# A fused gated-mixer layer on eight cores: weights of the pooling branch by row halves, the second token block by pairs, the sample rows finished inside the merge, a third product buffer

## The chip, the cores and the metric

The kernel runs on the eight NeuronCores of one Trainium2 chip as one program. Core c computes prompt c of eight (2048 tokens by 1024 features) and 16 of the 128 one-token samples; nothing is exchanged between cores. The metric is device time in microseconds (us) of the slowest core.

## The reference, cut to what matters

```python
mod = silu(c) @ w_ada + b_ada; shift, scale, gate = split(mod, 3)
h = rmsnorm(x, norm_gain) * (1 + scale) + shift
a, ga, u, v, gb, ma, mb = split(h @ w_in)          # 512 x5, 1024 x2 columns
ya = pool_mixer(a) * silu(ga)       # trailing means over 2/4/8/16 tokens, minus a, per-group 128x128 map
yb = gelu(u) * (tril(W_s) @ layernorm(gelu(v)) + b) * silu(gb)     # chunks of 128 tokens
merged = sigmoid(ma) * (ya @ w_branch_a) + sigmoid(mb) * (yb @ w_branch_b)
x = x + gate * (merged @ w_out)
y = rmsnorm(x, final_gain)
```

Outputs are y for prompts and samples, and small state tensors (last pooling inputs, normalised v rows).

## The kernel before, in words

One list, `order`, names stages; each engine's program walks it and emits its own part of every stage, so the list fixes each engine's queue, and semaphores tie them. Activations are feature-major in bf16: `hT[128, 8, 16 + 2048]` holds 8 groups (k) of 128 features by 16 sample columns and 2048 prompt columns, in four blocks b of 512 tokens (four token tiles t).

**Opening.** SyncE issues every load of x in `order`, without waits: tiles 0 to 3 and the sample's, then the f32 weights of a (`wa_f`, two column halves of [128, 8, 256], 1 KB rows in HBM), then tiles 4 to 15. GpSimd issues the cast loads (f32 in HBM to bf16) of the other weights, first `scale0` and `scale1`. For a tile, ScalarE squares it (`X`, L570), GpSimd takes the root (L923, L925), VectorE scales it into one of eight buffers `xn` (L729), TensorE transposes it (`T`, L395), and VectorE copies four tiles' transposes to hT (`E`, L769, four copies of 128x1024). TensorE's `warm` multiplies an identity into a bank nobody reads. `mod scale` gives the factor s1; ScalarE (L576) and VectorE (L750) multiply `wa_f` by s1 into the bf16 weights of a (`wa`). `a g b` (L433) is 8 matmuls of 512 columns for group g of block b, evicted by ScalarE (L591). The shift is added later (`R`).

**PSUM.** Every stage of TensorE takes its bank by one counter, round robin over the eight banks; before it writes, it waits for whatever reads the bank's last content:

```python
j = n_bank[0] % 8; n_bank[0] += 1
if held[j]:
    pe.wait_ge(s(held[j][0]), at(*held[j]))
```

**Middle.** v (L454), then u, gb, ga (all `feature_major`, L372) over five pieces of 412 or 414 columns. VectorE does the pooling mixer in 16 steps (`sum` L688 and L702, `mix` L711) put between the pieces of u and of ga by `steps.pop(0)`, and the spatial gate (`sgu`, L842, L847).

**Merge.** Two halves of four feature groups i by five pieces p: per (i, p) TensorE does ma, mb (L372), ba (L515), bb (L520); ScalarE two sigmoids (L645, L647), VectorE two products (L865, L868), GpSimd the sum `mergedT` (L986). `between` puts other work behind a merge step: the gate's rows, the sample's output rows (`out rows`, L535, L889), and `gated w k` (L882), in which VectorE multiplies the f32 rows k of w_out (`w_f32`, four rows at a time, in ring slots 1 and 2) by the broadcast gate into the bf16 weights.

**Output.** `outs` lists tiles 8 to 15, SAMPLE, 0 to 7. Per tile and half (512 columns) TensorE does 8 matmuls (L543); VectorE adds x (L900) and multiplies by the broadcast row final_gain (`fg_bc`) into `xg` (L906; two buffers, so it waits for the y of two tiles before); when both halves are in, ScalarE squares the tile (L663), takes the square root (L667), VectorE the reciprocal (`root2`, L911), ScalarE writes y = xg * r (`fin`, L675), and SyncE stores it. In `order` a tile's root2 and fin stand between the halves of the next tile, for the last tile before both of its halves. The last tile is squared in two halves (L655). SyncE loads `fg_bc`, the sample's x and x of tiles 0 to 7 (`xlo`) after the last merge matmul; the sample's slot uses no matmul: VectorE adds gate * out to x (L688) and goes on as for a tile, with 16 partitions.

## Time and profile before

| what | value |
|---|---|
| time, median of 3 runs | 443.12 us (442.48 to 443.83) |
| the profiled execution | 443.4 us, span of its slowest core (core 6) 441.8 us |
| spans of cores 0 to 7 | 439.0, 439.0, 441.0, 438.5, 440.7, 440.3, 441.8, 438.5 us |
| mean granted TensorE clock of the cores | 0.980 to 0.989 |
| busy on core 6 | PE 403.1 us (91%), DVE 235.9 (53%), ACT 183.4 (42%), POOL 109.0 (25%) |
| chain that ended last | PE 79%, DVE 6%, SP's queue 6%, DMA 3%, the rest 6% |

A profile gives one execution on its slowest core: start and duration of each instruction, what it waited for (the releaser), and the clock that TensorE was granted. Times are us from the first instruction of the core. The execution is 1.6 us longer than its slowest core's span.

### The profile page before, as it was taken

To read this page: it belongs to the slowest core of one execution; us is meant where nothing else is said; L and a number is where in the kernel's file an instruction comes from. 1 tells how busy PE (TensorE), PEld (TensorE's weight loads), DVE (VectorE), ACT (ScalarE), POOL (GpSimd) and SP (SyncE) were. 2 spreads that over 40 slices of the span, in tenths; PEclk is the share of its full clock that TensorE was granted. 3 is DMA by queue.
4 is the path that set the end of the run, shared out by engine and by line. 5 is a ranking of instruction groups with operands and counts; after the bars stand their busy time and mean duration, and the time that the engine had idled before them with its cause. 6 is when DMAs were issued, how large, how long until landed. Compare 5 with 4: busy or idle time off the path is not lost.

```text
span 441.8 us, 7342 instructions; the slowest of 8 cores (438.5 to 441.8 us)
## 1 busy us (share of the span) xinstructions
PE 403.1 (91%) x2393; PEld 217.0 (49%) x2408; DVE 235.9 (53%) x415; ACT 183.4 (42%) x326; POOL 109.0 (25%) x144
## 2 busy tenths in 40 slices
PE   0277899999999999999999999999999999999990
PEld 0243465445555665555555555554555555444440
DVE  0252564567899797743232332322337465487894
ACT  0618735887533333333222222221112222188785
POOL 1312540166400863200312212231213223000000
...
DMA packets 29342, 51.13 MB, mean 116 GB/s; under 512 B 1551, under 2 KB 20487, under 8 KB 29289
## 3 DMA queue, kind: packets, MB, share of 16 engines
...
## 4 chain that ended last, share of the span: by engine, by line
PE 79%; DVE 6%; SPq 6%; DMA 3%; issue 2%; ACT 2%; POOL 1%; DVEq 0%; ACTq 0%; POOLq 0%
PE pbk L372 38%; PE pbk L543 11%; PE pbk L515 6%; PE pbk L520 6%; PE pbk L454 6%; PE pbk L433 5%; DMA xin<-xp 3%; SPq L1002 3%; SPq L994 3%; DVE psw L702 2%; DVE apool L711 1%; PE pbk L395 1%; PE pbk L527 1%; PE pbk L535 1%; PE pbk L502 1%
## 5 line engine op out<-in xcount | busy, mean ns | idle before, releaser
L986 POOL TENSOR_TENSOR mergedT<-sma,smb 128x412 bf16<-128x412 bf16 (+1 forms) x40 | 41.0, 1026 | 148.4 <-DVE smb L868 148.4
L865 DVE TENSOR_TENSOR sma<-pbk,sma 128x412 bf16<-128x412 f32 (+1 forms) x40 | 23.5, 588 | 100.4 <-PE pbk L515 100.4
L372 PE MATMUL pbk<-hT,w_ma 128*128 128x412 bf16 (+1 forms) x320 | 62.4, 338 | 0.0
L372 PE MATMUL pbk<-hT,w_mb 128*128 128x412 bf16 (+1 forms) x320 | 62.4, 338 | 0.0
L645 ACT ACTIVATE sma<-pbk 128x412 bf16<-128x412 f32 (+1 forms) x40 | 20.6, 514 | 97.8 <-PE pbk L372 97.8
L543 PE MATMUL pbk<-w_out,mergedT 128*128 128x512 bf16 x250 | 54.9, 379 | 0.3
L372 PEld LDWEIGHTS pbk<-hT,w_ma 128*128 128x128 bf16 x320 | 31.0, 97 | 25.2 <-issue 0.9
L372 PEld LDWEIGHTS pbk<-hT,w_mb 128*128 128x128 bf16 x320 | 31.2, 97 | 24.7
L543 PEld LDWEIGHTS pbk<-w_out,mergedT 128*128 128x128 bf16 x256 | 25.0, 98 | 30.1
L515 PE MATMUL pbk<-sga,w_bab 128*128 128x412 bf16 (+1 forms) x160 | 34.5, 338 | 0.0
L520 PE MATMUL pbk<-ug,w_bab 128*128 128x412 bf16 (+1 forms) x160 | 34.4, 338 | 0.0
L647 ACT ACTIVATE smb<-pbk 128x412 bf16<-128x412 f32 (+1 forms) x40 | 20.6, 514 | 32.4 <-PE pbk L372 32.4
L433 PE MATMUL pbk<-hT,w_a 128*128 128x512 bf16 x123 | 30.9, 413 | 3.0 <-DVE w_a L750 1.5
L395 PE MATMUL pbk<-ident_b,xn 128*128 128x128 bf16 x128 | 10.8, 247 | 23.8 <-DVE xn L729 23.7
L372 PE MATMUL pbk<-hT,w_ga 128*128 128x412 bf16 (+1 forms) x160 | 31.2, 338 | 0.0
L372 PE MATMUL pbk<-hT,w_gb 128*128 128x412 bf16 (+1 forms) x160 | 30.1, 338 | 0.0
L372 PE MATMUL pbk<-hT,w_u 128*128 128x412 bf16 (+1 forms) x160 | 28.8, 338 | 0.0
L978 POOL TENSOR_TENSOR ug<-ug,sgb 128x412 bf16<-128x412 bf16 (+1 forms) x20 | 19.8, 1005 | 35.0 <-DVE ug L836 29.3
L454 PE MATMUL pbk<-w_v,hT 128*128 128x512 bf16 (+1 forms) x118 | 26.1, 379 | 0.1
L868 DVE TENSOR_TENSOR smb<-pbk,smb 128x412 bf16<-128x412 f32 (+1 forms) x40 | 23.5, 587 | 4.6 <-PE pbk L520 0.5
L433 PEld LDWEIGHTS pbk<-hT,w_a 128*128 128x128 bf16 x128 | 13.1, 104 | 19.2 <-issue 7.6
L395 PEld LDWEIGHTS pbk<-ident_b,xn 128*128 128x128 bf16 x128 | 9.0, 110 | 25.8 <-issue 25.3
...
## 6 DMA issues: line engine op xcount, KB each, us to landing
...
```

The lines of the kernel that those rows point to most:

```text
L372: ins = e.matmul(bk[:, 0:c1 - c0], w[:, k, j * 128:(j + 1) * 128], hT[:, k, c0:c1], start=k == 0, stop=k == 7)
L395: ins = e.transpose(views[k // 2][:, c0:c0 + 128], xn[x_order.index(t) % 8][:, k * 128:(k + 1) * 128], ident_b[:, :])
L433: ins = e.matmul(bk[:, :], slot_of["a"][:, k, g * 128:(g + 1) * 128], hT[:, k, NS + b * 512:NS + (b + 1) * 512], start=k == 0, stop=k == 7)
L454: ins = e.matmul(bk[0:P, :], hT[:, k, columns(t)], slot_of["v"][:, k, :], start=k == 0, stop=k == 7)
L515: ins = e.matmul(bk[:, 0:c1 - c0], w[:, 0, c, j * 128:(j + 1) * 128], sga[:, c, c0:c1], start=c == 0, stop=c == 3)
L520: ins = e.matmul(bk[:, 0:c1 - c0], w[:, 1, c, j * 128:(j + 1) * 128], ug[:, c, c0:c1], start=c == 0, stop=c == 3)
L543: ins = e.matmul(bk[:, :], mergedT[:, k, columns(t)], slot_of[f"out{hh}"][:, k, :], start=k == 0, stop=k == 7)
L645: e.activation(sma[n % 3][:, 0:w], bk[:, 0:w], AF.Sigmoid).then_inc(s("sma"), up("sma", (i, p)))
L647: e.activation(smb[n % 3][:, 0:w], bk[:, 0:w], AF.Sigmoid).then_inc(s("smb"), up("smb", (i, p)))
L865: e.tensor_tensor(sma[n % 3][:, 0:w], bk[:, 0:w], sma[n % 3][:, 0:w], ALU.mult).then_inc(s("t1"), up("t1", (i, p)))
L868: e.tensor_tensor(smb[n % 3][:, 0:w], bk[:, 0:w], smb[n % 3][:, 0:w], ALU.mult).then_inc(s("t2"), up("t2", (i, p)))
L986: e.tensor_tensor(mergedT[:, i, c0:c1], sma[n][:, 0:c1 - c0], smb[n][:, 0:c1 - c0], ALU.add).then_inc(s("merged"), up("merged", (i, p)))
```

## The change

- **a's weights.** `wa_f` is one tile [128, 8, 512]; the two loads bring row halves (k 0 to 3, then k 4 to 7; 2 KB rows in HBM) instead of column halves; the scaling is 4 + 4 instructions of 512 columns instead of 8 + 8 of 256. Block 0's matmuls go k 0 to 3 for all four groups, then k 4 to 7.
- **Block 1 by pairs.** T and E of block 1 are done for tiles 4 and 5, then for 6 and 7, in two banks each; a's matmuls of block 1 have 256 columns, 32 for each pair. Eight warming matmuls stand ahead of the first pair. The order of X on ScalarE among the evictions changes with it.
- **Pooling steps.** 10 instead of 12 in u's stage, 6 instead of 4 in ga's.
- **Sample in the merge.** `fg_bc` and the sample's x are loaded over `w_f32`'s rows once `gated w 5` has read them, and the sample's add, product, squares, root and output are stages `sample` after merge (6, 4) and `sample fin` after (7, 4); the root is GpSimd's. SAMPLE leaves `outs`.
- **Three buffers xg**, so that a product waits for the y of three tiles before.

```diff
-             + [sb("xouts", [NS, D], F32, O_SGA + 8192)])
+             + [sb("xouts", [NS, D], F32, O_RING + SLOT + 4096)])
...
-    wa_f = [sb(f"wa_f{i}", [128, 8, 256], F32, O_C + i * 8192) for i in range(2)]
+    wa_f = sb("wa_f", [128, 8, 512], F32, O_C)
...
-    fg_bc = sb("fg_bc", [128, D], F32, O_UG)
-    xg = [sb(f"xg{i}", [128, D], F32, O_UG + 8192 + i * 4096) for i in range(2)]
-    jk = sb("jk", [128, D], BF16, O_UG + 4096)
+    fg_bc = sb("fg_bc", [128, D], F32, O_RING + SLOT)
+    xg = [sb(f"xg{i}", [128, D], F32, O_UG + i * 4096) for i in range(3)]
+    xg_s = gate_s[0:NS, :]
+    jk = sb("jk", [128, D], BF16, O_UG + 12288)
+    jk_s = sb("jk_s", [NS, 512], BF16, O_TEMP + 13184)
...
-               (4, 4): [("gated w", 6)], (5, 4): [("gated w", 7)]}
+               (4, 4): [("out", "fg"), ("gated w", 6)], (5, 4): [("gated w", 7)], (6, 4): [("sample",)], (7, 4): [("sample", "fin")]}
...
-    order += [("T", 0), ("T", "s"), ("warm", 10), ("E", 0), ("E", "s"), ("mod", "scale", 0), ("mod", "scale", 1), ("wa", 0), ("wa", 1)]
+    order += [("T", 0), ("T", "s"), ("warm", 10, 0), ("E", 0), ("E", "s"), ("mod", "scale", 0), ("mod", "scale", 1), ("wa", 0)]
+    order += [("a", g, 0, 0) for g in range(4)] + [("wa", 1)]
...
-    order += [("a", 0, 0), ("X", 6), ("a", 1, 0), ("X", 7)] + pair(6) + [("W", "shift0"), ("W", "shift1"), ("W", "v")]
-    order += [("a", 2, 0), ("a", 3, 0), ("T", 1), ("E", 1)]
+    order += [("X", 4), ("X", 5)] + pair(4) + [("a", 0, 0, 1), ("a", 1, 0, 1), ("X", 6), ("a", 2, 0, 1), ("a", 3, 0, 1), ("X", 7)]
+    order += [("warm", 8, 1), ("T", 1, 0), ("E", 1, 0)] + pair(6) + [("W", "shift0"), ("W", "shift1"), ("W", "v")]
+    order += [("a", g, 1, 0) for g in range(4)] + [("T", 1, 1), ("E", 1, 1)]
     order += [("X", 8), ("X", 9)] + pair(8) + [("X", 10), ("X", 11)] + pair(10)
-    order += [("a", 0, 1), ("X", 12), ("X", 13)] + pair(12) + [("a", 1, 1), ("X", 14), ("X", 15)] + [("a", 2, 1), ("T", 2), ("E", 2), ("a", 3, 1)]
+    order += [("a", 0, 1, 1), ("X", 12), ("X", 13)] + pair(12) + [("a", 1, 1, 1), ("X", 14), ("X", 15)]
+    order += [("a", 2, 1, 1), ("T", 2), ("E", 2), ("a", 3, 1, 1)]
...
-            order += [("u", g, p)] + ([steps.pop(0)] if len(steps) > 4 else [])
+            order += [("u", g, p)] + ([steps.pop(0)] if len(steps) > 6 else [])
...
-    outs = [8, 9, 10, 11, 12, 13, 14, 15, SAMPLE, 0, 1, 2, 3, 4, 5, 6, 7]
+    outs = [8, 9, 10, 11, 12, 13, 14, 15, 0, 1, 2, 3, 4, 5, 6, 7]
...
+            elif stage == "T" and at_[0] == 1:
+                pair = at_[1]
+                views = [bank(("T", 1, pair, q), "xh", (1, pair, q))[:, :].bitcast(BF16) for q in range(2)]
+                for i in range(2):
+                    t = 4 + 2 * pair + i
+                    pe.wait_ge(s("xn"), at("xn", t))
+                    for k in range(8):
+                        c0 = (k % 4) * 256 + i * 128
+                        ins = e.transpose(views[k // 4][:, c0:c0 + 128], xn[x_order.index(t) % 8][:, k * 128:(k + 1) * 128], ident_b[:, :])
+                    ins.then_inc(s("xT"), up("xT", t))
...
+                g, b, *part = at_
+                bk = bank_of["a", g, b] if part == [1] else bank(("a", g, b), "a", (g, b))
+                ks = range(4 * part[0], 4 * part[0] + 4) if b == 0 else range(8)
+                r0, r1 = (256 * part[0], 256 * part[0] + 256) if b == 1 else (0, 512)
+                c0 = NS + b * 512
+                for k in ks:
+                    pe.wait_ge(s("xh"), at("xh", (1, part[0], k // 4) if b == 1 else (b, k // 2)))
+                    pe.wait_ge(s("waD" if k % 2 == 0 else "waA"), at("waD" if k % 2 == 0 else "waA", k))
+                    ins = e.matmul(bk[:, r0:r1], slot_of["a"][:, k, g * 128:(g + 1) * 128], hT[:, k, c0 + r0:c0 + r1],
                                    start=k == 0, stop=k == 7)
-                ins.then_inc(s("bank"), up("bank", ("a", g, b)))
+                if part != [0]:
+                    ins.then_inc(s("bank"), up("bank", ("a", g, b)))
...
+                act.wait_ge(s("s1"), at("s1", half))
+                for k in (4 * half + 1, 4 * half + 3):
+                    e.activation(slot_of["a"][:, k, :], wa_f[:, k, :], AF.Copy, scale=s1[:, k, 16:17]).then_inc(s("waA"), up("waA", k))
...
+            elif stage == "sample" and not at_:
+                act.wait_ge(s("x_new_s"), at("x_new_s", 0))
+                for hh in range(2):
+                    half = slice(hh * 512, (hh + 1) * 512)
+                    e.activation(jk_s[:, :], x_out[SAMPLE][:, half], AF.Square, scale=D ** -0.5, accum_out=ss_s[:, hh:hh + 1]).then_inc(
+                        s("yy_s"), up("yy_s", hh))
+                    act.wait_ge(s("yy_s"), at("yy_s", hh))
+            elif stage == "sample":
+                act.wait_ge(s("r2_s"), at("r2_s", SAMPLE))
+                act.wait_ge(s("xg_s"), at("xg_s", 0))
+                e.activation(x_out[SAMPLE][:, :], xg_s, AF.Copy, scale=r2[0:NS, SAMPLE:SAMPLE + 1]).then_inc(s("y_s"), up("y_s", 0))
...
+                dve.wait_ge(s("s1"), at("s1", half))
+                for k in (4 * half, 4 * half + 2):
+                    e.tensor_scalar(slot_of["a"][:, k, :], wa_f[:, k, :], s1[:, k, 16:17], None, ALU.mult).then_inc(s("waD"), up("waD", k))
...
+            elif stage == "E" and at_[0] == 1:
+                pair = at_[1]
+                c0 = NS + 512 + 256 * pair
+                dve.wait_ge(s("xT"), at("xT", 5 + 2 * pair))
+                for q in range(2):
+                    view = bank_of["T", 1, pair, q][:, :].bitcast(BF16).rearrange("p (k c) -> p k c", c=256)
+                    e.tensor_copy(hT[:, 4 * q:4 * q + 4, c0:c0 + 256], view).then_inc(s("xh"), up("xh", (1, pair, q)))
...
+            elif stage == "sample" and not at_:
+                dve.wait_ge(s(f"d_xr{SAMPLE}"), 16)
+                dve.wait_ge(s("gated"), at("gated", 1))
+                add(x_out[SAMPLE][:, :], x_out[SAMPLE][:, :], gate_s[0:NS, :]).then_inc(s("x_new_s"), up("x_new_s", 0))
+                dve.wait_ge(s("d_fg"), 16)
+                dve.wait_ge(s("x_new_s"), at("x_new_s", 0))
...
+                if n > 2:
+                    dve.wait_ge(s("y"), at("y", outs[n - 3]))
+                e.tensor_tensor(xg[n % 3][:, half], x_out[t][:, half], fg_bc[:, half], ALU.mult).then_inc(s("xg"), up("xg", (t, hh)))
...
+            elif stage == "sample" and not at_:
+                pool.wait_ge(s("yy_s"), at("yy_s", 1))
+                e.tensor_tensor(ss2[0:NS, SAMPLE:SAMPLE + 1], ss_s[:, 0:1], ss_s[:, 1:2], ALU.add).then_inc(s("ss_s"), up("ss_s", 0))
+                pool.wait_ge(s("ss_s"), at("ss_s", 0))
+                root(r2[0:NS, SAMPLE:SAMPLE + 1], ss2[0:NS, SAMPLE:SAMPLE + 1], NS, "r2_s", [SAMPLE])
...
+                        e.dma_start(out=wa_f[:, 4 * half:4 * half + 4, :], in_=w_from["a"][:, 4 * half:4 * half + 4, :]).then_inc(
...
+            elif stage == "out" and at_[0] == "fg":
+                sp.wait_ge(s("w_gated"), at("w_gated", (5, 1)))
+                e.dma_start(out=fg_bc[:, :], in_=fg_row.partition_broadcast(128)).then_inc(s("d_fg"), up("d_fg", 0, 16))
+                e.dma_start(out=x_out[SAMPLE][:, :], in_=xs).then_inc(s(f"d_xr{SAMPLE}"), up(f"d_xr{SAMPLE}", 0, 16))
+            elif stage == "sample" and at_:
+                sp.wait_ge(s("y_s"), at("y_s", 0))
+                e.dma_start(out=ys, in_=x_out[SAMPLE][:, :]).then_inc(s(f"d_y{SAMPLE}"), up(f"d_y{SAMPLE}", 0, 16))
             elif stage == "out" and at_ == [8, 0]:
                 sp.wait_ge(s("bank"), at("bank", ("bb", 7, 4)))
-                e.dma_start(out=fg_bc[:, :], in_=fg_row.partition_broadcast(128)).then_inc(s("d_fg"), up("d_fg", 0, 16))
-                for t in (SAMPLE, 0, 1, 2, 3, 4, 5, 6, 7):
+                for t in range(8):
```

## Rows read from the trace of the kernel before

**Rows 1.** Timeline from 374 us, core 6: start, duration, engine, line, form, [idle before, releaser].

```profile
376.35 55.20 PE L543 MATMUL pbk<-w_out,mergedT 128*128 128x512 bf16 x250
...
376.38 0.35 SPq L1048 DMA_DIRECT2D fg_bc<-fg_row  x1
...
378.13 0.69 DVE L900 TENSOR_TENSOR xhi<-pbk,xhi 128x512 f32<-128x512 f32 x1 [0.91 <-PE pbk L543]
...
383.27 0.69 DVE L906 TENSOR_TENSOR xg<-xhi,fg_bc 128x512 f32<-128x512 f32 x1 [4.44 <-DMA fg_bc<-fg_row]
```

**Rows 2.** Timeline, later in the output stage: one tile's cycle, then the sample's slot.

```profile
387.57 0.16 DVE L911 RECIPROCAL r<-r 128x1 f32<-128x1 f32 x1 [0.82 <-ACT r L667]
...
388.94 1.04 ACT L663 ACTIVATE jk<-xhi 128x1024 bf16<-128x1024 f32 x1
...
391.93 1.04 ACT L663 ACTIVATE jk<-xhi 128x1024 bf16<-128x1024 f32 x1
...
408.60 1.21 DVE L688 SCALAR_TENSOR_TENSOR xouts<-xouts,gate_s 16x1024 f32<-16x1024 f32 x1
```

**Rows 3.** Timeline of the last two tiles, core 6.

```profile
432.49 1.04 ACT L663 ACTIVATE jk<-xlo 128x1024 bf16<-128x1024 f32 x1
...
434.28 0.69 DVE L900 TENSOR_TENSOR xlo<-pbk,xlo 128x512 f32<-128x512 f32 x1
...
435.76 0.68 DVE L900 TENSOR_TENSOR xlo<-pbk,xlo 128x512 f32<-128x512 f32 x1
...
437.93 0.16 DVE L911 RECIPROCAL r<-r 128x1 f32<-128x1 f32 x1 [0.70 <-ACT r L667]
```

**Rows 4.** Timeline, end of the merge stage, core 6.

```profile
360.26 2.05 DVE L882 TENSOR_TENSOR w_out<-w_f,gateB 128x512 bf16<-128x512 f32 x2
...
372.29 0.59 DVE L868 TENSOR_TENSOR smb<-pbk,smb 128x412 bf16<-128x412 f32 x1
...
375.00 0.51 ACT L647 ACTIVATE smb<-pbk 128x412 bf16<-128x412 f32 x1 [0.82 <-PE pbk L372]
```

**Rows 5.** Timeline at the end of the u stage, core 6.

```profile
136.81 1.22 DVE L711 SCALAR_TENSOR_TENSOR apool<-apool,psw 128x1024 bf16<-128x1024 bf16 x1
...
138.94 0.24 PE L482 MATMUL pbk<-Dg,vns 16*128 16x16 bf16 x4 [0.91 <-DVE s_mid L842]
```

**Rows 6.** Timeline of TensorE in the opening, core 6.

```profile
40.24 1.27 PE L395 MATMUL pbk<-ident_b,xn 128*128 128x128 bf16 x16
...
44.54 0.61 PE L395 MATMUL pbk<-ident_b,xn 128*128 128x128 bf16 x8 [3.02 <-DVE xn L729]
...
47.84 7.16 PE L433 MATMUL pbk<-hT,w_a 128*128 128x512 bf16 x23 [1.32 <-DVE hT L769]
...
54.84 1.95 PE L395 MATMUL pbk<-ident_b,xn 128*128 128x128 bf16 x32
...
61.81 1.95 PE L395 MATMUL pbk<-ident_b,xn 128*128 128x128 bf16 x32
```

**Rows 7.** Timeline of ScalarE in the opening, core 6.

```profile
56.59 1.06 ACT L570 ACTIVATE xn<-xhi 128x1024 bf16<-128x1024 f32 x1 [1.23 <-DMA xhi<-xp]
...
57.65 0.58 ACT L591 ACTIVATE apool<-pbk 128x512 bf16<-128x512 f32 x1
```

**Rows 8.** Core 0: TensorE and then ScalarE, same columns.

```profile
60.13 1.95 PE L395 MATMUL pbk<-ident_b,xn 128*128 128x128 bf16 x32
...
56.37 1.06 ACT L570 ACTIVATE xn<-xhi 128x1024 bf16<-128x1024 f32 x1 [1.55 <-DMA xhi<-xp]
```

**Rows 9.** Busy time in stretches, core 6; the last three columns: granted clock, DMA share, GB/s.

```profile
44.50:47.80 3.30, 1.62 (x16) 1.37 (x18) 2.04 (x3) 2.56 (x7) 3.08 (x6) 0.59 1.00 340
47.80:52.00 4.20, 4.16 (x10) 1.43 (x10) 4.05 (x7) 1.91 (x4) 1.98 (x3) 0.51 1.05 281
```

**Rows 10.** DMA queues from 18 to 22 us, core 6: packets, MB, share of 16 engines.

```profile
q0 software_dynamic: 270, 0.54, 83.2%
q1 hardware_dynamic: 265, 0.21, 23.8%
```

More of the change, by code:

```diff
@@ L318, in emit @@
             order += before + [("out", t, 0), ("out", t, 1)]
-        elif t == SAMPLE:
-            order += before + [("out", t, 1)]
         else:
@@ L536, in pe_program @@
                     ins.then_inc(s("bank"), up("bank", ("out", SAMPLE, hh)))
-            elif stage == "out" and at_[0] != SAMPLE:
+            elif stage == "out" and at_[0] != "fg":
                 t, hh = at_
@@ L585, in act_program @@
                         s("rA"), up("rA", (b, k)))
-            elif stage == "a" and at_[0] != "s":
-                g, b = at_
+            elif stage == "a" and at_[0] != "s" and at_[2:] != [0]:
+                g, b = at_[:2]
                 bk = full(("a", g, b))
@@ L647, in act_program @@
                 e.activation(smb[n % 3][:, 0:w], bk[:, 0:w], AF.Sigmoid).then_inc(s("smb"), up("smb", (i, p)))
-            elif stage == "out" and at_[0] != "rows":
+            elif stage == "sample" and not at_:
[9 more added lines that the diff above has]
+                e.activation(x_out[SAMPLE][:, :], xg_s, AF.Copy, scale=r2[0:NS, SAMPLE:SAMPLE + 1]).then_inc(s("y_s"), up("y_s", 0))
+            elif stage == "out" and at_[0] not in ("rows", "fg"):
                 t, hh = at_
@@ L674, in act_program @@
                 act.wait_ge(s("xg"), at("xg", (t, 1)))
-                e.activation(x_out[t][0:P, half], xg[outs.index(t) % 2][0:P, half], AF.Copy, scale=r2[0:P, t:t + 1]).then_inc(
+                e.activation(x_out[t][0:P, half], xg[outs.index(t) % 3][0:P, half], AF.Copy, scale=r2[0:P, t:t + 1]).then_inc(
                     s("y"), up("y", t))
@@ L1052, in sp_program @@
                 t = at_[0]
-                out = ys if t == SAMPLE else yp[t * 128:(t + 1) * 128, :]
+                out = yp[t * 128:(t + 1) * 128, :]
                 if t == outs[-1]:
```

49 lines of the change are left out of this document (14 added, 35 removed).

## The prediction, made before the changed kernel ran

> **What bounds the kernel.** I read the page first: TensorE is busy for 91% of the span and the chain of waits runs through it for 79%, so a gain must come from a place where TensorE waits or from the end, where the other engines work after it. The waits and the timelines show three such places, all touched by the change. The spans of the cores differ by 3.3 us, and this comes from the opening: behind it every core does the same work.
>
> *The end.* TensorE writes 32 half tiles in 55.20 us, 1.725 us each, and VectorE takes the first at 378.13 [rows 1]. So half tile n (0 to 31) can be taken from 378.13 + 1.725 n, the last at 431.6. It is taken at 435.76 and the span ends at 441.8 [rows 3]. The lag arises twice: the first product waits 4.44 us for fg_bc [rows 1], and the sample's slot costs VectorE and ScalarE a tile's cycle without a matmul behind it. The cycle of the two engines is 2.99 us a tile (from Square to Square, 388.94 to 391.93 [rows 2]), TensorE's is 3.45; the lag heals by only 0.46 us a tile.
>
> *The u stage.* The pooling steps keep VectorE past TensorE's pace. TensorE stands 0.91 us for it before the sample's gate matmul [rows 5].
>
> *The opening.* TensorE has finished tiles 4 and 5 at 41.5, waits 3.02 us for tile 6 and 1.32 us for the copy to hT, then runs at a low clock: granted 0.59 and 0.51 of full in 44.5 to 52.0, that is mostly at 1.2 instead of 2.4 GHz, after those idle stretches [rows 6, 9]. 24 matmuls take 7.0 us there (47.84 to 54.84) where 24 at full clock take 5.2.
>
> **The end, worked out.** What the change leaves there is 16 tiles at TensorE's pace. Tile 6's first half (n = 28) comes at 426.43, its second at 428.15. ScalarE's Square of tile 6 can't start before 428.15 + 0.69 (add) + 0.1 = 428.9; but it also stands behind the Copy of tile 5, whose reciprocal is queued on VectorE behind add and product of tile 6's first half (1.48 us, as 434.28 to 435.76 [rows 3]): 427.91, and from a reciprocal to the next Square it takes 1.37 (387.57 to 388.94 [rows 2]): 429.28. The trace has it at 432.49 [rows 3], so 3.2 us later. From there the chain stays as it is: reciprocal of 6, add (7, 0), add (7, 1) at 435.76 - 3.2 = 432.6, after the bank (431.6), then 6.0 us to the end of the span. The end gains 3.2. Bounds: nothing if the lag comes back from another source, and 435.76 - 431.6 = 4.2 if only the last bank counted. I take 3.2. The third buffer xg costs and gives nothing: in this rhythm the y of two tiles before is done more than 1 us before the product wants its buffer.
>
> **The sample in the merge.** It issues two loads on SP, VectorE's add and product (1.21 us each for 16 rows [rows 2]), two Squares of 512 columns and a Copy on ScalarE, three small operations on GpSimd, one store. The loads can go when gated w 5 is done, 362.3 [rows 4]. fg_bc landed 6.9 us after its issue when x followed it in the queue (about 376.4 to 383.27 [rows 1]), so it is there by 369.2; VectorE wants it after merge (6, 4), at 372.9 [rows 4]. VectorE is then free until the products of merge (7, 4) at about 376.1; 2.5 us fit. ScalarE's two Squares, each no more than the 1.04 us of 1024 columns [rows 2], run from 374.1 to 376.2 at most, so the second sigmoid of merge (7, 4) comes up to 1.7 us late (it stood at 375.00 [rows 4]) and its products up to 1 us. Queued behind are only mergedT (7, 4), read from tile 12 on (the ninth half tile, 14 us later), and two banks, wanted again from the fifth half tile on. SP, which waits for y_s until about 378.5, issues the xlo loads 1.3 us later than now; they are wanted from 405. Cost zero; without this cover, up to the 2.5 us.
>
> **Pooling steps.** Two mixes of 1.22 us and small parts [rows 5] leave u's stage: the 0.91 us wait goes. In ga's stage they delay the last mix by two mixes and two slots' products, some 3.8 us by estimate; TensorE runs up to four slots (eight banks, two a slot) ahead of VectorE there before it must wait, and GpSimd's load of bab0, which waits for the last mix, is wanted only in the merge, more than ten slots on. Gain 0.9; bounds 0.9 and, should ga's stage give it back by one mix, -0.3.
>
> **The opening, worked out.** By TensorE's work alone the change gives much: from 40.2, 8 warming matmuls (1.7), the first pair's transposes (1.0), the copy (1.1), 32 matmuls of half width (3.45), transposes 1.0, copy 1.1, matmuls 3.45, T 2 (1.95), eight a matmuls twice (3.45): T 3 could start at 58.4 instead of 61.81 [rows 6]. T 3's last tile is ready only at about 60.8, since x of tile 15 arrives at 56.5 [rows 7]; that leaves at most 2.4 us.
>
> But the banks shift. Counting `bank` calls: before, T 2 took banks 3 to 6 and a (0, 2), a (1, 2) took 0 and 1, last held by a (0, 1) and a (1, 1). Now T 2 takes 5, 6, 7, 0, the last two held by a (0, 1) and a (1, 1), and a (0, 2) takes bank 1, held by a (2, 1). ScalarE evicts a (1, 1) behind X 12 and X 13, and a (2, 1) behind X 15. X 15 waits for DMA until 56.59, and the eviction behind it runs from 57.65 for 0.58 [rows 7]. So a (0, 2) can't start before 58.4, and T 3 not before 58.4 + 3.45 = 61.8: where it starts now. On core 6 everything won ahead is lost in this new wait: zero. On other cores the same rule (X 15 + 5.2) gives a loss where T 3 starts earlier now: core 0 has X 15 at 56.37 and T 3 at 60.13 [rows 8], so 1.5 us later, but its span is 2.8 us shorter. The slowest core decides: 0. Bounds: -2.4, and the loss by the clock below.
>
> *a's weights.* Doubling the rows changes no byte. Software queue (scale1) and hardware queue share the engines by turns, 270 records against 265, of 197 and 57 ns (0.832 and 0.238 x 16 engines x 4 us, divided) [rows 10]. With rows twice as long a hardware turn is at most 57 ns longer; in these 4 us there are 17 turns (270 / 16), with a few behind them some 1.2 us that scale1 lands later, and the first a matmuls move by 0 to 1.2. On core 6 the warming matmuls hide part, and all of it lies ahead of the new wait: 0.
>
> The Trainium skill (DMA: Bandwidth & Descriptors, Queues, rings and completion order) says that an engine drains a whole packet of typically 9 to 17 descriptors from one queue before it switches; by that the row length would not shift the shares and scale1 would land as now. Either way the sum has 0 for it.
>
> **Sum.** Span 441.8 - 3.2 - 0.9 + 0 = 437.7, with 1.6 around it 439.3 against the profiled 443.4. The median is 0.3 below the profiled run: 439.0.
>
> **Rivals.**
> 1. *The clock falls in the new gaps.* TensorE now waits about 1.6 us ahead of T 2 and 1.9 us ahead of a (0, 2), and it does so right before the part that counts. Before, the clock fell after waits of 3.0 and 1.3 us. One fall cost 1.8 us of the a matmuls (7.0 - 5.2); at most it costs half of its 6.8 us (the stretches of [rows 9], weighted by how far the clock was down), 3.4. For it: the gaps; against it: each gap is shorter. Then 439.0 + 1.8 to 3.4 = 440.8 to 442.4.
> 2. *The opening gains.* x of tile 15 or its eviction comes earlier, because longer rows move better or the pairs free ScalarE sooner: up to 2.4 more, 436.6. Against it: DMA is full throughout (share 1.0 [rows 9]) and its bytes are the same.
> 3. *The end keeps its lag* because VectorE's and ScalarE's cycle isn't shorter than TensorE's when all run abreast, or the row comes late: the 3.2 stay, 442.2, no change that can be told.
> 4. *Slower.* The chopped opening keeps the clock at half from the first pair to T 3: three half-width groups, T 2 and the two groups of block 2 take twice their time, about 9 us more, 448. It decides from a loss of 5.5 us, that is 11 us of half clock on the path; the trace shows 6.8 us.
>
> **Chances.** Forecast 0.52 (438 to 440); rival 1 0.22, rival 2 0.12, rival 3 0.09, rival 4 0.05. The range 436.4 to 442.1 takes in the first three and little of rival 3. The likeliest case's own range is 438.0 to 440.2. About 0.3% (1.3 us) is all that a measurement can tell from no change: faster 0.85, same 0.10, slower 0.05.
>
> **What would show it.** The first product follows the first add by 0.8 us, and Square to Square is 3.45 us in the output stage with ScalarE waiting for VectorE; the last add starts about 1 us after its bank. TensorE doesn't wait before the sample's gate matmul in the u stage. In the opening, TensorE waits for an eviction by ScalarE before a (0, 2), and T 3 starts 5.2 us after X 15 on every core. If T 3 starts well before that, my count of banks is wrong; if the granted clock drops after 52 us, rival 1 holds; if VectorE's adds in the output stage still lag the matmuls, the end is wrong.

## The result, and the profile after

The changed kernel takes 440.3 us (median) against 443.1 before: ratio 0.9940, 95% interval 0.9924 to 0.9956, a gain of 2.8 us where 4.1 were forecast (439.0). It is inside the range 436.4 to 442.1, and at the edge of the forecast case's own 438.0 to 440.2. Measured once more, beside the last three kernels below, it took 439.8 against 443.0, ratio 0.9923 (0.9903 to 0.9943), a gain of 3.2. Executions in which one die ran disturbed, tens of us longer, are left out of every number here.

The time is that of the slowest of eight cores, and which one that is changes from execution to execution. So I use a second figure as well: the span averaged over all cores and all executions of a kernel (below, the mean core span). It scatters less, by 0.1 to 0.4 us from execution to execution. It goes from 439.5 to 437.2.

The profiled executions split into four stretches, read from the timelines of every core (start of the last transpose of T 3, the transposes of token block 3; first output matmul; last reciprocal; end of the span):

| us | before, core 6 | after, core 4 | difference | before, mean of 8 | after, mean of 8 | difference |
|---|---|---|---|---|---|---|
| to the last transpose of T 3 | 63.5 | 64.1 | +0.5 | 62.6 | 63.1 | +0.5 |
| to the first output matmul | 312.8 | 311.8 | -1.0 | 312.7 | 311.7 | -1.0 |
| to the last reciprocal | 61.6 | 58.4 | -3.2 | 60.4 | 58.6 | -1.8 |
| to the end | 3.9 | 4.1 | +0.3 | 4.3 | 4.0 | -0.3 |
| span | 441.8 | 438.4 | -3.4 | 439.9 | 437.2 | -2.6 |

So the pooling steps gave what was forecast, on every core. The end gave it on the core that was read, and little more than half of it on the mean core. The opening, which had 0, cost half a microsecond. (Differences are taken before rounding.)

**The end after.** Timeline of the changed kernel's slowest core, in the output stage and at its last tile (start, duration, engine, line, form, idle time before and its releaser):

```profile
375.87 55.20 PE L564 MATMUL pbk<-w_out,mergedT 128*128 128x512 bf16 x250
...
377.65 0.69 DVE L940 TENSOR_TENSOR xhi<-pbk,xhi 128x512 f32<-128x512 f32 x1 [0.33 <-PE pbk L564]
378.45 0.69 DVE L945 TENSOR_TENSOR xg<-xhi,fg_bc 128x512 f32<-128x512 f32 x1
...
387.44 1.04 ACT L694 ACTIVATE jk<-xhi 128x1024 bf16<-128x1024 f32 x1
...
390.85 1.04 ACT L694 ACTIVATE jk<-xhi 128x1024 bf16<-128x1024 f32 x1
391.47 0.69 DVE L940 TENSOR_TENSOR xhi<-pbk,xhi 128x512 f32<-128x512 f32 x1 [0.24 <-PE pbk L564]
...
432.10 0.68 DVE L940 TENSOR_TENSOR xlo<-pbk,xlo 128x512 f32<-128x512 f32 x1
...
434.27 0.17 DVE L950 RECIPROCAL r<-r 128x1 f32<-128x1 f32 x1 [0.69 <-ACT r L698]
```

The first product follows its add by 0.8 us [rows 1: 5.1]; Square to Square is 3.41 [rows 2: 2.99], TensorE's pace; VectorE's adds wait for TensorE. The last add stood 59.41 after the first output matmul [rows 1, 3], now 56.23: 3.2 less, the forecast's number.

**The sample in the merge**, same core:

```profile
361.90 0.35 SPq L1093 DMA_DIRECT2D fg_bc<-fg_row  x1
...
372.32 1.20 DVE L719 SCALAR_TENSOR_TENSOR xouts<-xouts,gate_s 16x1024 f32<-16x1024 f32 x1
...
373.63 1.80 DVE L933 TENSOR_TENSOR gate_s<-xouts,fg_bc 16x1024 f32<-16x1024 f32 x1
...
375.63 0.51 ACT L665 ACTIVATE sma<-pbk 128x412 bf16<-128x412 f32 x1 [0.20 <-ACT jk_s L672]
...
378.61 4.96 SPq L1101 DMA_DIRECT2D xlo<-xp  x8
```

It runs where the forecast put it. The product took 1.80 where 1.21 was taken from the nearest row; the sigmoids of merge (7, 4) come late (the first 0.24 before the first output matmul, where the second had stood 1.35 before it [rows 4, 1]), and VectorE reaches the first output bank at 377.65, 1.78 after the first output matmul, as it did before [rows 1]. Nothing waits for it: cost zero.

**The u stage**, same core: TensorE goes from one group to the next where it had stood 0.91 us [rows 5].

```profile
138.50 0.25 PE L503 MATMUL pbk<-Dg,vns 16*128 16x16 bf16 x4
138.69 2.63 PE L377 MATMUL pbk<-hT,w_gb 128*128 128x414 bf16 x14
```

Between 64 and 370 us TensorE waits 0.9 to 1.0 us on each core before, all of it here, and not at all after: ga's stage gives nothing back.

**The opening after.** TensorE, then ScalarE, then VectorE of core 4:

```profile
28.77 1.76 PE L431 MATMUL pbk<-cT,w_scale 128*128 128x17 bf16 x64 [1.55 <-DMA w_scale<-w_ada]
32.16 9.43 PE L453 MATMUL pbk<-hT,w_a 128*128 128x512 bf16 x31 [1.63 <-DVE w_a L781]
41.43 1.89 PE L417 MATMUL pbk<-w_scale,ident_b 128*128 128x512 bf16 x8
...
45.15 3.81 PE L453 MATMUL pbk<-hT,w_a 128*128 128x256 bf16 x32 [0.94 <-DVE hT L800]
...
50.81 2.94 PE L453 MATMUL pbk<-hT,w_a 128*128 128x256 bf16 x24 [0.94 <-DVE hT L800]
55.50 1.95 PE L411 MATMUL pbk<-ident_b,xn 128*128 128x128 bf16 x32 [1.76 <-ACT apool L611]
...
58.61 3.90 PE L453 MATMUL pbk<-hT,w_a 128*128 128x512 bf16 x15 [0.28 <-issue]
62.34 1.95 PE L411 MATMUL pbk<-ident_b,xn 128*128 128x128 bf16 x32
```

```profile
52.10 0.60 ACT L611 ACTIVATE apool<-pbk 128x512 bf16<-128x512 f32 x1 [4.24 <-PE pbk L453]
52.59 1.05 ACT L591 ACTIVATE xn<-xhi 128x1024 bf16<-128x1024 f32 x1
...
56.18 1.05 ACT L591 ACTIVATE xn<-xhi 128x1024 bf16<-128x1024 f32 x1
```

```profile
56.06 1.42 DVE L760 TENSOR_SCALAR xn<-xhi,rr 128x1024 bf16<-128x1024 f32 x2 [2.16 <-POOL rr L964]
57.56 2.48 DVE L806 COPY hT<-pbk 128x1024 bf16<-128x1024 bf16 x4
```

A bank wait is there, but one step earlier than the prediction put it: T 2 waits 1.76 us for ScalarE's eviction of a (1, 1), on all eight cores. The wait that it announced, ahead of a (0, 2), is not there on this core (58.61: 0.28 us, and for no eviction); only core 5 has it (1.43 us). And X 15 (56.18) doesn't wait for DMA as it did [rows 7]; it waits for its turn on ScalarE, which had stood idle 4.24 us until TensorE gave it a (0, 1). T 3 was to start 5.2 us after X 15 on every core; it starts 5.3 after it on cores 2 and 5, and 6.1 to 6.2 on the other six. From the start of the eight warming matmuls to T 2 it is 14.07 or 14.08 us on all eight cores, and from T 2 to T 3 6.84 on those six: a chain that starts at TensorE. The granted clock is at full from 40 us on, where it had been near half in 44 to 52 us [rows 9].

### The profile page after: what moved, and what is told of

Its sections match the earlier page's. It is cut to its first block, busy times and chain, and to the rows that moved or that the text cites. A ratio compares the mean times of both kernels' runs of the same rounds, so it can differ in the third digit from the quotient of the medians.

```text
span 438.4 us, 7415 instructions; the slowest of 8 cores (435.3 to 438.4 us)
## 1 busy us (share of the span) xinstructions
PE 404.5 (92%) x2434; PEld 220.1 (50%) x2448; DVE 235.4 (54%) x410; ACT 182.2 (42%) x323; POOL 108.3 (25%) x147
## 4 chain that ended last, share of the span: by engine, by line
PE 89%; DMA 6%; ACT 2%; issue 1%; DVE 1%; POOL 0%; ACTq 0%; DVEq 0%; POOLq 0%
PE pbk L377 45%; PE pbk L564 11%; PE pbk L453 7%; PE pbk L541 6%; PE pbk L536 6%; DMA w_scale<-w_ada 6%; PE pbk L475 6%; PE pbk L411 1%; PE pbk L511 1%; PE pbk L548 1%; PE pbk L556 1%; PE pbk L523 1%; PE pbk L464 1%; PE pbk L431 1%; ACT xlo L706 0%
## 5 line engine op out<-in xcount | busy, mean ns | idle before, releaser
L1026 POOL TENSOR_TENSOR mergedT<-sma,smb 128x412 bf16<-128x412 bf16 (+1 forms) x40 | 41.9, 1047 | 141.9 <-DVE smb L905 141.9
L377 PE MATMUL pbk<-hT,w_ma 128*128 128x412 bf16 (+1 forms) x320 | 62.4, 338 | 0.0
L377 PE MATMUL pbk<-hT,w_mb 128*128 128x412 bf16 (+1 forms) x320 | 62.4, 337 | 0.0
L453 PE MATMUL pbk<-hT,w_a 128*128 128x512 bf16 (+1 forms) x156 | 31.5, 355 | 3.9 <-DVE hT L800 1.9
L667 ACT ACTIVATE smb<-pbk 128x412 bf16<-128x412 f32 (+1 forms) x40 | 20.6, 514 | 31.6 <-PE pbk L377 31.6
L1018 POOL TENSOR_TENSOR ug<-ug,sgb 128x412 bf16<-128x412 bf16 (+1 forms) x20 | 18.1, 910 | 35.8 <-DVE ug L873 26.4
L411 PE MATMUL pbk<-ident_b,xn 128*128 128x128 bf16 x96 | 7.9, 248 | 20.4 <-DVE xn L760 18.6
L453 PEld LDWEIGHTS pbk<-hT,w_a 128*128 128x128 bf16 x160 | 15.6, 102 | 18.1 <-issue 9.3
L541 PEld LDWEIGHTS pbk<-ug,w_bab 128*128 128x128 bf16 x160 | 15.6, 98 | 12.3
```

Of the source, the lines that this page charges most:

```text
L377: ins = e.matmul(bk[:, 0:c1 - c0], w[:, k, j * 128:(j + 1) * 128], hT[:, k, c0:c1], start=k == 0, stop=k == 7)
L453: ins = e.matmul(bk[:, r0:r1], slot_of["a"][:, k, g * 128:(g + 1) * 128], hT[:, k, c0 + r0:c0 + r1], start=k == 0, stop=k == 7)
L541: ins = e.matmul(bk[:, 0:c1 - c0], w[:, 1, c, j * 128:(j + 1) * 128], ug[:, c, c0:c1], start=c == 0, stop=c == 3)
L667: e.activation(smb[n % 3][:, 0:w], bk[:, 0:w], AF.Sigmoid).then_inc(s("smb"), up("smb", (i, p)))
L1018: e.tensor_tensor(ug[:, g, c0:c1], ug[:, g, c0:c1], sgb[gb_order.index((g, p)) % 3][:, 0:c1 - c0], ALU.mult).then_inc(s("yb"), up("yb", (g ...
L1026: e.tensor_tensor(mergedT[:, i, c0:c1], sma[n][:, 0:c1 - c0], smb[n][:, 0:c1 - c0], ALU.add).then_inc(s("merged"), up("merged", (i, p)))
```

## The experiments

The first four ran on one chip, the next four on a second, the last four on a third, each beside the kernel before (medians 443.1, 443.0 and 443.0). The last two columns come from the profiled execution: the mean over its cores, and the range over them (where only a mean is given, it says so).

| kernel | median, us | ratio, 95% interval | mean core span | last transpose of T 3 | first output matmul to last reciprocal |
|---|---|---|---|---|---|
| before | 443.1 | 1 | 439.5 | 62.6 | 59.8 to 61.6 |
| changed | 440.3 | 0.9940 (0.9924, 0.9956) | 437.2 | 63.1 | 58.4 to 58.6 |
| r1, end only | 440.3 | 0.9943 (0.9929, 0.9956) | 437.2 | 61.8 | 58.4 to 58.6 |
| r2, opening only | 443.2 | 1.0005 (0.9992, 1.0018) | 439.4 | 62.3 | 59.2 to 61.4 |
| r3, end and steps | 439.2 | 0.9919 (0.9904, 0.9935) | 436.5 | 62.3 | 58.4 to 58.6 |
| r4, banks | 440.0 | 0.9931 (0.9917, 0.9945) | 436.9 | 62.5 | 58.4 to 58.6 |
| r5, banks, early x | 438.1 | 0.9885 (0.9861, 0.9909) | 435.1 | 61.0 | 58.4 to 58.6 |
| r7, one warm | 439.5 | 0.9908 (0.9885, 0.9931) | 436.1 | 61.6 | 58.4 to 58.6 |
| r8, row alone | 441.5 | 0.9960 (0.9946, 0.9975) | 438.7 | 62.5 | 59.9 to 60.1 |
| r9, sample alone | 441.0 | 0.9952 (0.9934, 0.9971) | 437.7 | 61.8 | 58.4 to 61.4 |
| r6, short rows | 439.6 | 0.9921 (0.9901, 0.9941) | 436.9 | 62.4 | mean 58.6 |
| r10, best | 436.9 | 0.9856 (0.9832, 0.9880) | 434.2 | 59.4 | mean 58.6 |
| r11, row halves | 438.3 | 0.9888 (0.9864, 0.9912) | 435.8 | 61.4 | mean 58.6 |
| r12, changed, again | 439.8 | 0.9923 (0.9903, 0.9943) | 437.0 | 62.8 | mean 58.6 |

### The change in three parts: r1, r2, r3

r1 takes the hunks of the output stage, the sample, fg's row and the three buffers; r2 those of a's weights, the pairs and the warming matmuls; r3 is r1 and

```diff
-            order += [("u", g, p)] + ([steps.pop(0)] if len(steps) > 4 else [])
+            order += [("u", g, p)] + ([steps.pop(0)] if len(steps) > 6 else [])
```

> Before plus the end alone: fg's row and the sample's output in the merge, three product buffers; the opening and the pooling steps as before. Main theory: the end is worth what the recorded working says, 3.2 us, whatever happens in the opening, so 439.9 where before takes 443.1 (ratio 0.9928). In the trace TensorE's first output matmul to the last reciprocal takes 58.4 us (61.6 before), Square to Square is 3.4 us. Rival: the end gives about 2.0 and the opening about 0.8, adding up to the 2.8 measured for the whole: then 441.1 (ratio 0.9955).

> Before plus the opening alone: row halves of a's weights, block 1 by pairs, eight warming matmuls; the end and the pooling steps as before. Main theory: the opening, for which the prediction has 0, costs about 0.5 us on the slowest core: 443.6 (ratio 1.001), T 3 starts on average 0.5 us later than before, mod's first matmul 0.6 later, and T 2 waits about 1.8 us for ScalarE's eviction. Rival 1: the opening is neutral and the changed kernel's later T 3 is the scatter of one execution: 443.1. Rival 2: it gains, up to the 2.4 us of the prediction's bound: 440.7 to 442.5, and the end is then worth less than 3.2.

> Before plus the end and the two pooling steps that move from u's stage to ga's; the old opening. Main theory: 3.2 + 0.9 = 4.1 us less than before, 439.0 (ratio 0.9907), so 0.9 better than the end alone and about 0.5 to 1.3 better than the full change, whose opening costs. From the start of T 3 to the first output matmul 313.5 us (314.5 before). Rival: the full change is the best there is, so its opening gains: then this is at 440.3 or above (ratio 0.994 or more). Second rival: the pooling steps give their 0.9 back in ga's stage: 439.9, equal to the end alone.

The end alone gives 2.8 us where 3.2 were expected; its own stretch is 58.4 to 58.6 on every core, as expected. The steps add 1.1 by the medians, 0.7 by the mean core span, and 1.0 by the stretch from T 3 to the first output matmul (312.66 to 311.63 on the mean core): the 0.9 holds, and the rival that ga's stage takes it back is out. Together they come to 439.2, better than the whole change. The opening alone is neutral within what can be told (-0.04 in mean core span), the first rival and not the 0.5 expected; its T 3 is no later than in the profile of the kernel before. In company it seems to cost: from r3 to the changed kernel 1.1 us by the first medians, 0.6 with the repeat r12 (0.2 by the two ratios, 0.9919 and 0.9923, whose intervals overlap), 0.5 to 0.7 in mean core span. T 3 scatters from one profiled execution to another, by 0.8 us among the five kernels with the old opening (61.8 to 62.6, mean 62.2); the changed kernel, r2 and r12 have 62.7 on average, 0.5 later. The first mod matmul is 0.6 later on average in the kernels with row halves of 2 KB (28.4 to 28.7, against 27.7 to 28.1), so this part is no scatter. How much of a cost between 0 and 0.7 us is scatter stays open.

### Which half of the end counts: r8, r9

r8: fg's load is moved alone; the sample's slot stays.

```diff
-    fg_bc = sb("fg_bc", [128, D], F32, O_UG)
+    fg_bc = sb("fg_bc", [128, D], F32, O_RING + SLOT)
-               (4, 4): [("gated w", 6)], (5, 4): [("gated w", 7)]}
+               (4, 4): [("out", "fg"), ("gated w", 6)], (5, 4): [("gated w", 7)]}
```

r9: the end as in r1, but the row comes late.

```diff
-                e.dma_start(out=fg_bc[:, :], in_=fg_row.partition_broadcast(128))...
+                e.dma_start(out=fg_bc[0:NS, :], in_=fg_row.partition_broadcast(NS))...
...
                 sp.wait_ge(s("bank"), at("bank", ("bb", 7, 4)))
+                e.dma_start(out=fg_bc[NS:128, :], in_=fg_row.partition_broadcast(128 - NS))...
```

> Before with fg's row alone moved: loaded over the f32 weights in the merge; the sample's slot stays between tiles 15 and 0, two product buffers. In the kernel before, seven cores of the profiled execution wait 2.0 to 3.7 us for the row and the slowest 4.4, and 7 tiles at 0.46 us heal 3.2. Theory A (the sample's slot makes the lag that is left at the end, the row's wait adds only where it is above some 3 us): from the first output matmul to the last reciprocal all cores take 59.8 to 60.1 (before: 59.8 to 61.5), and the time falls by about 1 us, to 442.1 (ratio 0.9977). Theory B (the prediction's wording, by which both make the lag in like parts): 441.2 to 441.6 (0.996). Theory C: the row is all of it: 440.3.

> Before with the sample's output alone done in the merge, and three product buffers: 16 rows of fg are loaded early for it, the other 112 rows late, ahead of x's rows, as before. Theory A (the sample's slot makes the lag; 16 tiles heal a wait of 4.4 for the row): from the first output matmul to the last reciprocal 58.6 on every core, as with the end alone, and the same time, 440.3 (ratio 0.9943). Theory B (both make the lag): the cores that wait longest for the row keep 1 us or more of it: 441.2 to 441.6.

The first product's wait for the row, in the kernel before on core 1 (core 6 stands in [rows 1]), and in r9 on core 1 and core 4:

```profile
379.16 0.69 DVE L906 TENSOR_TENSOR xg<-xhi,fg_bc 128x512 f32<-128x512 f32 x1 [1.95 <-DMA fg_bc<-fg_row]
```

```profile
380.94 0.69 DVE L921 TENSOR_TENSOR xg<-xhi,fg_bc 128x512 f32<-128x512 f32 x1 [5.09 <-DMA fg_bc<-fg_row]
...
385.89 0.69 DVE L921 TENSOR_TENSOR xg<-xhi,fg_bc 128x512 f32<-128x512 f32 x1 [8.05 <-DMA fg_bc<-fg_row]
```

The row the prediction read, 4.44 us [rows 1], is the longest of the eight: the others wait 2.1, 2.0, 3.7, 2.3, 2.5, 2.0 and 2.4. Beside the length of their last stretch, all the kernels fall in line:

| wait for the row, us | sample's slot in the output stage | to the last reciprocal |
|---|---|---|
| none (r8) | yes | 59.9 to 60.1 |
| 2.0 to 2.5 (before) | yes | 59.8 to 60.1 |
| 3.7 (before) | yes | 61.1 |
| 4.4 (before) | yes | 61.6 |
| none (r1, changed) | no | 58.4 to 58.6 |
| 4.5 to 5.1 (r9) | no | 58.4 to 58.6 |
| 6.3, 6.5, 6.9, 8.1 (r9) | no | 59.6, 59.8, 60.0, 61.4 |

The sample's slot costs 1.5 us on every core (together with the third buffer, which the kernels without the slot all have). The row costs nothing while its wait is 2.5 us or less with the slot, 1.0 at 3.7 and 1.5 at 4.4; without the slot nothing up to 5.1. Theory A holds for the stretches, but its "on every core" missed in r9, where four cores wait 6.3 us or more and keep 1.0 to 2.8 us. By the time theory B looks right (441.5 and 441.0), for two reasons: r9 made the row later than before, because on SP it now stands behind the store of ys (4.5 to 8.1 us of wait), and r8's 1.5 us fits the row's scatter, if that falls on the core that sets the time. In the kernel before the cores that are last into the output stage tend to wait longest (core 6 and core 2; in r2, cores 4 and 6 wait 4.7 us of 1.3 to 4.7), so the slowest core carries both.

### The banks and the order on ScalarE: r4, r5

```diff
                 b = at_[0]
+                n_bank[0] += 6 if b == 2 else 0
                 views = []
```

r5 has this and

```diff
-    order += [("a", 0, 1, 1), ("X", 12), ("X", 13)] + pair(12) + ...
+    order += [("X", 12), ("X", 13), ("a", 0, 1, 1)] + pair(12) + ...
```

> The changed kernel with one line more: ahead of T 2 the bank counter skips six, so that T 2 takes banks 3 to 6 as before and no longer waits for ScalarE's evictions of a (0, 1) and a (1, 1). Main theory (banks and the order on ScalarE and VectorE bind together): T 2's wait of 1.76 us goes; T 3 starts 0.5 to 1.4 us earlier on the cores where VectorE is ready, and not at all where VectorE's xn 12 and xn 13 delay the copy of T 2. The slowest core gains 0 to 0.5: 439.8 to 440.3. Rival (the prediction's account, in which the bank shift alone costs the opening its gain of up to 2.4): 437.9 to 438.5. Rival 2: nothing at all, since the copies of block 2 set a (0, 2) on every core: 440.3.

> The changed kernel with the bank counter skipped ahead of T 2, and X 12 and X 13 on ScalarE ahead of the eviction of a (0, 1) instead of behind it. Main theory: what holds T 3 is the chain eviction of a (0, 1), X 12, X 13, xn 12, xn 13 on VectorE, copy of T 2; with the X's ahead of the eviction it is about 1 us shorter, so T 3's last transpose comes 0.5 to 1.5 us earlier than with the banks alone (62.5 on average there), and the time is 438.5 to 439.5 where the banks alone give 439.95. Rival: x of tiles 14 and 15 lands too late for that, so nothing: 439.9. Second rival: x of tile 12 is not there yet when ScalarE comes to it, the eviction is held up behind it, and it is 0.5 to 1 us slower.

r4: the wait of T 2 goes, and most of it comes back one step later, as the main theory had it. TensorE and VectorE of its core 1:

```profile
52.34 1.95 PE L412 MATMUL pbk<-ident_b,xn 128*128 128x128 bf16 x32
54.12 1.04 PE L454 MATMUL pbk<-hT,w_a 128*128 128x256 bf16 x8
56.98 4.11 PE L454 MATMUL pbk<-hT,w_a 128*128 128x512 bf16 x16 [1.82 <-DVE hT L807]
```

```profile
54.82 1.42 DVE L761 TENSOR_SCALAR xn<-xhi,rr 128x1024 bf16<-128x1024 f32 x2 [2.16 <-POOL rr L965]
56.15 2.48 DVE L807 COPY hT<-pbk 128x1024 bf16<-128x1024 bf16 x4
```

From T 2 to T 3 it is 8.6 us on all eight cores (6.84 in the changed kernel). VectorE has the copy of T 2 queued behind xn 12 and xn 13, these behind GpSimd's root, and the root behind X 12 and X 13, which ScalarE does after the eviction of a (0, 1). r5 moves only these two operations, which don't need the eviction, and gains 1.8 us on r4 in mean core span, 2.1 on the changed kernel: T 2 starts at 50.1 to 53.4, and T 3 6.84 after it on seven cores (7.8 on core 4). Its core 1:

```profile
52.53 1.95 PE L412 MATMUL pbk<-ident_b,xn 128*128 128x128 bf16 x32
...
59.37 1.95 PE L412 MATMUL pbk<-ident_b,xn 128*128 128x128 bf16 x32
```

T 3's last transpose comes 1.5 us earlier than in r4, the most that was expected, and the time is 438.1 where 438.5 to 439.5 was. The shift of the banks does make T 2 wait, but taking that wait away alone gives 0.3 us: the order on ScalarE binds next. The two Squares without the skipped banks weren't tried, so their 1.8 us is shown only on top of it.

### The warming matmuls and the clock: r7

```diff
-    order += [("warm", 8, 1), ("T", 1, 0), ("E", 1, 0)] + pair(6) + ...
+    order += [("warm", 1, 1), ("T", 1, 0), ("E", 1, 0)] + pair(6) + ...
```

> The changed kernel with one warming matmul in place of eight ahead of the first pair of block 1. Theory A (the eight keep the clock up, the idle time alone made it fall in the kernel before): the granted clock falls again at about 45 to 52 us as in the kernel before, and T 3 comes 1 to 3 us later: 441 to 443. Theory B (the eight only stand in the way; the pairs of half width keep TensorE busy often enough): T 2 comes up to 1.7 us earlier, but X 14 and X 15 hold T 3 anyway: 439.8 to 440.3, as the changed kernel.

Busy time in stretches, core 6 of the changed kernel and core 6 of r7; the third column from the right is the granted clock:

```profile
44.00:48.00 4.00, 3.06 (x28) 2.50 (x27) 2.92 (x4) 3.61 (x8) 4.00 (x5) 1.00 1.01 324
48.00:52.00 4.00, 3.05 (x35) 2.48 (x33) 2.17 (x4) 0.04 (x1) 1.93 (x5) 1.00 1.07 205
```

```profile
44.00:48.00 4.00, 3.34 (x39) 2.93 (x36) 2.18 (x3) 2.74 (x6) 3.79 (x5) 1.00 0.99 311
48.00:52.00 4.00, 2.94 (x24) 2.21 (x24) 3.57 (x6) 2.43 (x4) 2.04 (x3) 1.00 1.03 196
```

With one warming matmul the clock stays at full from 36 to 56 us on all cores. (On one core it was 0.65 in 56 to 60, after TensorE had waited 1.95 and 2.46 us for evictions there.) The mean core span falls by 1.1 (0.9 against r12), the ratio to 0.9908. Theory A is out, and B's "X 14 and X 15 hold T 3 anyway" as well: what the seven others took, 1.5 us of TensorE's time, was on the path.

### Rows of a's weights, and the pairs: r6, r11, r12

r6 loads each row half by two transfers of 1 KB a row; all else is the changed kernel. r11 is r3 with the row halves and block 0's new order, block 1 whole. Both against the changed kernel, r6 first:

```diff
-        e.dma_start(out=wa_f[:, 4 * half:4 * half + 4, :], ...)
+        for c in (0, 256):
+            e.dma_start(out=wa_f[:, 4 * half:4 * half + 4, c:c + 256], ...)
```

```diff
-    order += [("X", 4), ("X", 5)] + pair(4) + [("a", 0, 0, 1), ("a", 1, 0, 1), ("X", 6), ("a", 2, 0, 1), ("a", 3, 0, 1), ("X", 7)]
-    order += [("warm", 8, 1), ("T", 1, 0), ("E", 1, 0)] + pair(6) + ...
-    order += [("a", g, 1, 0) for g in range(4)] + [("T", 1, 1), ("E", 1, 1)]
+    order += [("X", 4), ("X", 5)] + pair(4) + [("a", 0, 0, 1), ("X", 6), ("a", 1, 0, 1), ("X", 7)]
+    order += pair(6) + ...
+    order += [("a", 2, 0, 1), ("a", 3, 0, 1), ("T", 1), ("E", 1)]
```

> The changed kernel with each row half of a's weights loaded by two transfers, of 1 KB a row as before, in place of one with 2 KB. With the old loads the first mod matmul starts at 27.9 on average (five profiled kernels, eight cores each), with the new ones at 28.5 (five kernels); the first a matmul at 31.1 and 31.6. Theory A (longer rows of the hardware queue make scale1, in the software queue, land later): 27.9 and 31.1 again, and TensorE's own path moves T 3 with it: 0.5 us less than the changed kernel of this same chip. Theory B (queues take turns by something else than rows, or the order of the scaling of a's weights is what moves): 28.5 stays, no change.

> Before with the end, the pooling steps and the row halves of a's weights; block 1 is done whole as before, without pairs and their warming matmuls. Against the end and the pooling steps alone (439.2): theory A (what the opening costs comes from scale1 landing 0.6 later): 439.5 to 439.9, first mod matmul at 28.5. Theory B (it comes from the pairs and the eight warming matmuls): 439.2. Theory C: evictions of block 0 come later, since its four groups now close together, and hold X 6 and X 7: 440.3 or more.

> The changed kernel itself once more, on the chip of the other three, so that they are compared with it directly. Theory A (the opening costs 0.1 to 0.8, what the two comparisons so far gave): ratio 0.9935 to 0.9945 against before. Theory B (the 440.3 of its first measurement was high by chance and the opening is neutral): the time of the end with the pooling steps, 439.2, ratio 0.992.

DMA queues from 18 to 26 us on core 6 of the changed kernel, then of r6, the core with the largest difference (packets, MB, share of 16 engines):

```profile
q0 software_dynamic: 463, 0.94, 72.4%
q1 hardware_dynamic: 466, 0.75, 34.1%
```

```profile
q0 software_dynamic: 499, 0.99, 73.9%
q1 hardware_dynamic: 704, 0.64, 30.4%
```

With short rows the software queue moves more and the hardware queue less: on the mean core 0.95 MB and 0.72, where r12, which ran beside r6, has 0.92 and 0.80. Scale1 lands earlier: the first mod matmul is at 27.85 (28.4 in r12), the first a matmul at 30.9 (31.6), block 0 done at 38.6 (40.2; part of this is the clock, which was at full on more cores). The row length does shift the shares, if not one record for one (499 to 704 here). The Trainium skill (DMA: Bandwidth & Descriptors, Queues, rings and completion order) states that an engine drains a whole packet of descriptors from one queue before it switches. The prediction drew from this that the row length would shift nothing, which does not follow: a turn counted in descriptors brings more bytes when the rows are longer. The counts here agree with the rule in that reading as well as with turns of one record, and cannot tell the two apart. But x comes later in return (X 11 starts at 46.3 on average, 45.5 in r12) and only 0.4 us of the 1.5 reach T 3: on core 6 X 15 waits for DMA until 54.96, and T 3 is at 60.38, 5.4 behind it, the prediction's rule. Here the wait that the prediction had announced does appear, behind the last Square (the second line is ScalarE's):

```profile
57.15 3.40 PE L453 MATMUL pbk<-hT,w_a 128*128 128x512 bf16 x15 [2.52 <-ACT apool L611]
...
54.96 1.06 ACT L591 ACTIVATE xn<-xhi 128x1024 bf16<-128x1024 f32 x1 [1.99 <-DMA xhi<-xp]
```

So the time is that of the changed kernel (439.6 and 439.8), not the 0.5 less that theory A expected.

r12 is at theory B's ratio (0.9923 for 0.992); its interval holds A's too.

r11 is the surprise: 438.3. None of its theories had a gain, and it is 0.9 better than r3 (different chips; 0.7 in mean core span) and 1.5 better than the changed kernel beside it. Its first mod matmul is as late as expected (28.5), but x is 1.7 to 2 us earlier (X 11 starts at 45.5, X 15 at 54.1; r3: 47.2 and 56.1), and block 1 done whole waits for x rather than for TensorE. Its clock falls as before. Core 6 of r11:

```profile
40.32 1.24 PE L400 MATMUL pbk<-ident_b,xn 128*128 128x128 bf16 x16
43.35 0.61 PE L400 MATMUL pbk<-ident_b,xn 128*128 128x128 bf16 x8 [1.79 <-DVE xn L749]
...
46.25 6.50 PE L442 MATMUL pbk<-hT,w_a 128*128 128x512 bf16 x23 [1.32 <-DVE hT L788]
52.59 1.95 PE L400 MATMUL pbk<-ident_b,xn 128*128 128x128 bf16 x32
```

TensorE waits 1.79 us for tile 6 where it waited 3.02 [rows 6] (1.8 to 2.0 on all cores, before 1.8 to 3.0). So of the opening's parts the row halves gain 0.7 to 0.9, by executions on two chips, and the pairs with their eight warming matmuls cost 1.2 to 1.5. The row halves are longer rows, fewer scaling instructions and block 0's new order together; which of them gains was not tried.

### Put together: r10

r10 is r5 with one warming matmul.

> The changed kernel with three things: the bank counter skipped ahead of T 2, X 12 and X 13 ahead of the eviction of a (0, 1), and one warming matmul for eight. The first two gave 2.0 us over the cores' mean span against the changed kernel (437.2 to 435.1), the third 1.1 alone. Theory A (TensorE's own path binds, so they add up until x of tiles 14 and 15 binds): 437.0 to 437.8, T 3's last transpose at 60.0 on average (61.0 without the third). Theory B (x of tile 15 binds already): 438.1 to 438.7, as without the third.

436.9 us, 6.1 less than before (0.9856): theory A, a little below its 437.0. The gains nearly add up (2.1 and 1.1 alone, 2.8 to 3.0 together), and T 3's last transpose is at 59.4. Its core 6:

```profile
39.17 0.38 PE L418 MATMUL pbk<-w_scale,ident_b 128*128 128x512 bf16 x1
...
49.81 1.95 PE L412 MATMUL pbk<-ident_b,xn 128*128 128x128 bf16 x32
...
53.07 3.90 PE L454 MATMUL pbk<-hT,w_a 128*128 128x512 bf16 x15 [0.43 <-DVE hT L807]
56.81 1.95 PE L412 MATMUL pbk<-ident_b,xn 128*128 128x128 bf16 x32
```

From the warming to T 2 it is 10.6 us instead of 14.1. On all eight cores ScalarE now waits for the DMA of tile 15 (X 15 at 53.1). That it is the next bound is not shown: T 3 is 7.0 to 7.5 us behind T 2, against 6.84 at TensorE's own pace, and what TensorE waits for in between on core 6 is the copy of T 2 (0.43).

## Why the prediction was right, and where not

**The end, -3.2: the mechanism right, the size read from the extreme core.** Its own stretch went from 61.6 to 58.4 on the slowest cores, 60.4 to 58.6 on the mean. Alone it is worth 2.8 (r1). The term was worked out on core 6 with a wait of 4.44 us, the longest of the eight; on a core that waits 2.0 us the same stretch gains 1.5. So the term for the end was 0.4 too large. The prediction named both sources of the lag and did not weigh them: the slot is the part that every core pays, the row only a part that scatters.

**The sample in the merge, 0; three buffers, 0.** The sample: confirmed by the trace and r1. The third buffer was not tried by itself.

**The pooling steps, -0.9: right.** The wait is gone on every core and its stretch is 1.0 shorter; r3 against r1 gives 0.7 to 1.1.

**The opening, 0: this step failed.** It said "T 3 not before 58.4 + 3.45 = 61.8 ... everything won ahead is lost in this new wait: zero", with X 15's DMA as the anchor. T 3 of the slowest core did come near there (62.3), for another reason: that the number nearly held was luck. Two chains lead to T 3: one from x of tile 15 (+ 5.3 on cores 2 and 5, 5.4 on core 6 of r6), and one from TensorE itself, block 0's end + 20.9 (14.08 + 6.84). The prediction counted the second as 18.2 (40.2 to 58.4). It had the shifted banks of T 2, but put the wait that they make ahead of a (0, 2) and not ahead of T 2, where it takes 1.9 us (from the second pair's transposes to T 2 6.7 us here, 4.8 in r4); the other 0.8 is TensorE's own work, which took longer than the sum had it, most of it behind T 2 (6.84 for 6.3). So it called TensorE's chain slack when it bound. Then what delays its start is not hidden: the prediction's "the first a matmuls move by 0 to 1.2 ... all of it lies ahead of the new wait: 0" became +0.5 on the first a matmul and +0.5 on T 3, as averages over the kernels with either opening. Its size of the delay was right, its cover was not there. Only r2, the opening alone, measured the 0 that was forecast, so the cost of this step in the whole is known no better than 0 to 1.1 us.

**Rivals.** Rival 1 (the clock falls in the new gaps) did not happen in the changed kernel: the clock is at full from 40 us on. It did on one core each of r6 and r7, after waits of 2.1 and 2.5 us ahead of a (0, 2). Rival 2's reason (longer rows move x better) has support: x of tile 11 comes 0.2 to 0.8 later in r6 than in the two executions of the changed kernel, and r11 gains 0.7 to 0.9. In the changed kernel TensorE's chain hides it. Rivals 3 and 4 are out.

**The sum.** Forecast: -3.2 - 0.9 + 0 = -4.1. Measured in parts: -2.8 - 1.1 + 0.6 to 1.1 = -2.8 to -3.3, and as a whole -2.8 and -3.2.
